# Expert weight units that hold half of a phase's contraction for all four experts of a quad

### What is the reference?

```python
def grouped_moe(h, router_w, router_bias, w1, w3, w2):
    ...
    _, e_idx = lax.top_k(jnp.where(e_mask, sel, -jnp.inf), TOP_K)   # 2 of 32
    gate = jnp.take_along_axis(scores, e_idx, axis=1)
    gate = gate / jnp.sum(gate, axis=-1, keepdims=True)
    ...
    def expert_block(args):
        xb, e = args
        return (jax.nn.silu(xb @ w1[e]) * (xb @ w3[e])) @ w2[e]
    ...
```

### Which lines change?

A unit now holds half of a phase's contraction for all four experts, in four transfers of 512 KB, where it held the whole of the phase for two experts in two transfers of 1 MB. In the source each partition's run of 8 KB is cut into two of 4 KB, one for each of the phase's two units. TensorE waits for one unit at a time, in the middle of a phase too, and frees it after its half; in the second projection (`down`) the halves of the contraction become the outer loop and the halves of the output the inner one. The semaphore counts double with the transfers.

```diff
--- before.py
+++ after.py
@@ -1229,23 +1229,24 @@
             assert all(ring.newest[(slot0 + u) % RING] <= n0 + u - RING for u in range(RING))
             for i in range(FIRST_QUADS):
                 for u in range(UNITS):
-                    ring.add(("moe", layer, i, u), None, 8, 512, loads=2)
+                    ring.add(("moe", layer, i, u), None, 8, 512, loads=QUAD)
 
             def load_experts(sp):
-                def half(u, j, expert):
-
-                    phase = u // 2
+                def quarter(u, j, expert):
+
+                    phase, part = divmod(u, 2)
                     w = A[("exp_w1", "exp_w3", "exp_w2")[phase // 2]][layer]
                     k, n = (4, 512) if phase < 4 else (2, D)
                     rows = slice((phase % 2) * k * P, (phase % 2 + 1) * k * P)
                     at = slice(expert, expert + 1) if isinstance(expert, int) else bass.ds(expert, 1)
-                    source = w[at, rows, :].rearrange("a (p k) n -> p (a k) n", p=P)
-                    return ring_buffer[:, (slot0 + u) % RING, j * 2048:(j + 1) * 2048].rearrange("p (k n) -> p k n", k=k), source
+                    ks = slice(part * k // 2, (part + 1) * k // 2)
+                    source = w[at, rows, :].rearrange("a (p k) n -> p a k n", p=P)[:, :, ks, :].rearrange("p a k n -> p (a k) n")
+                    return ring_buffer[:, (slot0 + u) % RING, j * 1024:(j + 1) * 1024].rearrange("p (k n) -> p k n", k=k // 2), source
 
                 def load(u, j, i, expert):
                     if j == 0:
                         sp.wait_ge(weights_used, n0 + u - RING + 1 + UNITS * i)
-                    to, source = half(u, j, expert)
+                    to, source = quarter(u, j, expert)
                     sp.dma_start(to, source).then_inc(weights_landed[(slot0 + u) % RING], 16)
 
                 def load_more(u, j, i, expert, live):
@@ -1253,20 +1254,20 @@
                         sp.wait_ge(weights_used, n0 + UNITS * (FIRST_QUADS - 2) + RING + u + 1)
                     if j == 0:
                         sp.wait_ge(more_used, m0 + u + 1 + UNITS * i)
-                    to, source = half(u, j, expert)
+                    to, source = quarter(u, j, expert)
                     sp.dma_start(to, source, cond=(live > 0)).then_inc(more_landed[(slot0 + u) % RING], 16)
 
                 for u in range(UNITS):
-                    for j in range(2):
-                        load(u, j, 0, 2 * (u % 2) + j)
+                    for j in range(QUAD):
+                        load(u, j, 0, j)
                 sp.wait_ge(table_ready, 2 * layer + 1)
 
                 def load_quad(i):
                     expert = [sp.value_load(order[0:1, bass.ds(QUAD * i + j, 1)], min_val=0, max_val=N_EXPERTS - 1)
                               for j in range(QUAD)]
                     for u in range(UNITS):
-                        for j in range(2):
-                            load(u, j, i, expert[2 * (u % 2) + j])
+                        for j in range(QUAD):
+                            load(u, j, i, expert[j])
 
                 with sp.Fori(1, FIRST_QUADS - 1) as i:
                     load_quad(i)
@@ -1281,13 +1282,12 @@
                         expert = [sp.value_load(table[0:1, 0, a], min_val=0, max_val=N_EXPERTS - 1) for a in at]
                         live = [sp.value_load(table[0:1, 1, a], min_val=0, max_val=1) for a in at]
                         for u in range(UNITS):
-                            for j in range(2):
-                                b = 2 * (u % 2) + j
-                                load_more(u, j, i, expert[b], live[b])
+                            for j in range(QUAD):
+                                load_more(u, j, i, expert[j], live[j])
                     with sp.Else():
                         sp.wait_ge(more_used, m0 + RING + UNITS * i)
                         for slot in range(RING):
-                            sp.drain().then_inc(more_landed[slot], 64)
+                            sp.drain().then_inc(more_landed[slot], 128)
                         sp.drain().then_inc(more_used, UNITS)
                 sp.wait_ge(more_used, m0 + RING + UNITS * MORE_QUADS)
                 load_quad(FIRST_QUADS - 1)
@@ -1341,20 +1341,22 @@
 
                     slot = (slot0 + u) % RING
                     if freed is more_used:
-                        pe.wait_ge(more_landed[slot], 64 * MORE_QUADS * layer + 32 * (u // RING + 1) + 64 * i)
+                        pe.wait_ge(more_landed[slot], 128 * MORE_QUADS * layer + 64 * (u // RING + 1) + 128 * i)
                     else:
-                        pe.wait_ge(weights_landed[slot], base[slot] + 32 * (u // RING + 1) + 64 * i)
-                    return [ring_buffer[:, slot, j * 2048:(j + 1) * 2048] for j in range(2)]
+                        pe.wait_ge(weights_landed[slot], base[slot] + 64 * (u // RING + 1) + 128 * i)
+                    return [ring_buffer[:, slot, j * 1024:(j + 1) * 1024] for j in range(QUAD)]
 
                 def up(i, u0, phase, tokens, bank, ready, freed=weights_used, one=None):
 
-                    halves = [w.rearrange("p (k n) -> p k n", k=4) for h in range(2) for w in unit(i, u0 + 2 * phase + h, freed or one or weights_used)]
                     for k in range(4):
+                        if k % 2 == 0:
+                            parts = [w.rearrange("p (k n) -> p k n", k=2)
+                                     for w in unit(i, u0 + 2 * phase + k // 2, freed or one or weights_used)]
                         for j in range(QUAD):
                             c = slice(SLOTS * j, SLOTS * j + SLOTS)
-                            ins = pe.matmul(ps[c, bank, :], tokens[:, 4 * phase + k, c], halves[j][:, k, :],
+                            ins = pe.matmul(ps[c, bank, :], tokens[:, 4 * phase + k, c], parts[j][:, k % 2, :],
                                             start=(phase == 0 and k == 0), stop=(phase == 1 and k == 3))
-                            if freed is not None and k == 3 and (j == 1 or j == 3 and phase == 0):
+                            if freed is not None and j == 3 and (k == 1 or k == 3 and phase == 0):
                                 ins.then_inc(freed, 1)
                             if one is not None and k == j == 0:
                                 ins.then_inc(one, 1)
@@ -1372,20 +1374,20 @@
                     ins.then_inc(p_turned, 1)
 
                 def down(i, phase, tokens, banks, freed=weights_used, one=None):
-                    halves = [w.rearrange("p (k n) -> p k n", k=2) for h in range(2) for w in unit(i, 8 + 2 * phase + h, freed or one or weights_used)]
-                    for half, bank in enumerate(banks):
-                        for k in range(2):
+                    for k in range(2):
+                        parts = unit(i, 8 + 2 * phase + k, freed or one or weights_used)
+                        for half, bank in enumerate(banks):
                             for j in range(QUAD):
                                 c = slice(SLOTS * j, SLOTS * j + SLOTS)
                                 ins = pe.matmul(ps[c, bank, :], tokens[:, 2 * phase + k, c],
-                                                halves[j][:, k, half * 512:(half + 1) * 512],
+                                                parts[j][:, half * 512:(half + 1) * 512],
                                                 start=(phase == 0 and k == 0), stop=(phase == 1 and k == 1))
                                 if one is not None and half == k == j == 0:
                                     ins.then_inc(one, 1)
-                                if freed is not None and half == k == 1 and (j == 1 or j == 3 and phase == 0):
+                                if freed is not None and half == 1 and j == 3 and (k == 0 or phase == 0):
                                     ins.then_inc(freed, 1)
-                        if phase:
-                            ins.then_inc(y_ready, 1)
+                            if phase and k:
+                                ins.then_inc(y_ready, 1)
 
                 def combine(b, weights, values, opens=False, freed=weights_used):
                     if opens:
```

### Where does the old version spend its time?

The page is one execution under the profiler, slowest core; times in us unless marked ns, Lnnn a source line. Parts: engine busy times, 40 slices in busy tenths (PEclk is TensorE's granted clock), DMA queues, the critical chain, the costliest instruction groups (busy, mean ns, idle before and its releaser), DMA issues. The chain is left out here.

```text
span 2131.2 us, 23074 instructions
## 1 busy us (share of the span) xinstructions
PE 1744.6 (82%) x9294; PEld 1015.3 (48%) x9295; DVE 495.7 (23%) x1196; ACT 222.5 (10%) x534; POOL 92.8 (4%) x125
## 2 busy tenths in 40 slices
PE   5999977867556577876666659899999999999998
PEld 3754543322222154322222216757885586668853
DVE  1213462111011035411111016851000203420001
ACT  1002121000000021000000002321000212110000
POOL 1001001000000001920000000000000000000000
PEclk9999999988888789988888879999999999999999
DMA  9969259999999985999999994144325434124330
GB/s 362 404 239 369 113 205 409 421 421 422 422 422 422 405 335 236 414 406 421 422 422 422 421 408 174 40 158 145 134 98 205 168 123 153 40 89 158 119 138 20
DMA packets 122668, 581.16 MB, mean 273 GB/s; under 512 B 10820, under 2 KB 15272, under 8 KB 67160
## 3 DMA queue, kind: packets, MB, share of 16 engines
q1 hardware_dynamic: 120416, 573.92, 67.2%
q10 hardware_dynamic: 1064, 3.17, 0.4%
q0 software_dynamic: 1104, 2.86, 0.4%
HBM read 578.88 MB, written 1.05 MB: 272 GB/s over the span
## 5 line engine op out<-in xcount | busy, mean ns | idle before, releaser
L1355 PE MATMUL ps<-ring_buffer,arena 128*32 128x512 f32 x2048 | 303.2, 749 | 181.1 <-DMA ring_buffer<-in_exp_w 178.4
L1912 PE MATMUL ps<-hT,ring_buffer 128*128 128x256 f32 x1408 | 306.8, 380 | 4.3 <-issue 2.6
L1912 PEld LDWEIGHTS ps<-hT,ring_buffer 128*128 128x128 f32 x1408 | 266.7, 190 | 44.1 <-issue 6.4
L1355 PEld LDWEIGHTS ps<-ring_buffer,arena 128*32 128x32 f32 x2048 | 80.1, 134 | 391.0 <-issue 331.1
L1380 PE MATMUL ps<-ring_buffer,arena 128*32 128x512 f32 x1088 | 151.5, 708 | 96.6 <-DMA ring_buffer<-in_exp_w 85.6
L1920 PE MATMUL ps<-ring_buffer,arena 128*128 128x512 f32 x352 | 154.2, 595 | 3.0 <-DVE arena L1953 1.9
L1380 PEld LDWEIGHTS ps<-ring_buffer,arena 128*32 128x32 f32 x1088 | 40.2, 128 | 196.8 <-issue 185.2
L1551 DVE TENSOR_TENSOR arena<-arena,ps 128x512 f32<-128x512 f32 x18 | 19.1, 1063 | 412.2 <-PE ps L1355 412.2
L1920 PEld LDWEIGHTS ps<-ring_buffer,arena 128*128 128x128 f32 x352 | 65.9, 190 | 90.4 <-issue 87.7
L1953 DVE TENSOR_TENSOR arena<-arena,ps 128x256 f32<-128x256 f32 x44 | 18.5, 421 | 292.9 <-ACT arena L1947 292.9
L2451 PE MATMUL ps<-hT,ring_buffer 128*128 128x256 f32 x384 | 84.4, 380 | 2.0 <-issue 1.0
(11 more groups left out here) (508 smaller groups left out, 1554.8 us busy)
## 6 DMA issues: line engine op xcount, KB each, us to landing
ring_buffer<-in_exp_w SPq DMA_DIRECT2D x384, 1024.0 KB, 18.7
ring_buffer<-in_ffn_w SPq DMA_DIRECT2D x30, 2048.0 KB, 8.4
ring_buffer<-in_ada_w SPq DMA_DIRECT2D x24, 2048.0 KB, 12.7
ring_buffer<-in_c_w_in SPq DMA_DIRECT2D x8, 2048.0 KB, 8.8
ring_buffer<-in_attn_w_in SPq DMA_DIRECT2D x6, 2048.0 KB, 15.7
ring_buffer<-in_ab_w_in SPq DMA_DIRECT2D x3, 2048.0 KB, 18.3
ring_buffer<-in_ffn_w SPq DMA_DIRECT2D x6, 1024.0 KB, 7.8
ring_buffer<-in_attn_w_o SPq DMA_DIRECT2D x2, 2048.0 KB, 12.8
```

Of the source, the lines that this page charges most:

```text
L1355: ins = pe.matmul(ps[c, bank, :], tokens[:, 4 * phase + k, c], halves[j][:, k, :], start=(phase == 0 and k == 0), stop=(phase == 1 and k = ...
L1912: ins = pe.matmul(ps[:, f % 8, i * S:(i + 1) * S], w[:, k, j * P:(j + 1) * P], hT[:, k, :], start=(k == 0), stop=(k == KD - 1))
```

### How fast was the old version?

| | us |
|---|---|
| time, median of 3 | 2134.47 |
| time of the profiled execution | 2133.07 |
| its span | 2131.2 |
| PE busy (matmul) | 1744.6 (82%) |
| DVE busy | 495.7 (23%) |
| ACT busy | 222.5 (10%) |

### What happened to the run time?

Run time went up by 0.65%.

The changed kernel takes 2146.58 us (median of 5 runs, 2145.88 to 2151.04) against 2132.42 us for the kernel before, measured with it: the ratio is 1.0065, 95% interval 1.0051 to 1.0079. It is 14 us slower, in the upper half of the predicted range, on the side of 0.5% to which the prediction gave 0.35.

A forecast was written before the change was run, and what follows sets the result against it. The prediction took the expert weight stream through the DMA engines to bound both expert stages. It summed 2134.5 + 12 (shorter runs) - 3 (earlier frees) - 5 (stage ends) to about 2139 us, range 2122 to 2160.

The forecast's parts named there:

- The expert stream sets the pace in both expert stages: Both expert stages: weight transfers fill the DMA engines at 422 GB/s, 954 us, while TensorE is busy 34.68 of 54 us.
- 4 KB runs cost 12 us: Expert weight stream: 4 KB runs move 417 GB/s against 422, so the expert bytes take 966 us, 12 more.
- the strongest way to slower: Rival, expert stream: alternate 4 KB pieces move 408 GB/s, 987 us, 33 more, about 2160 us; slower overall had 0.35.
- Issuing does not bind: Expert transfers: 512 KB lasts about 1.24 us, a transfer waits 18.7 us from issue to landing; no cost expected.
- Finer waits and frees give back 3 + 5 us: Expert stages: earlier slot frees give back 3 us, matmuls run before each stage's last transfer wait 5 us.
- the shorter end of a stage: End of each expert stage: about half the last 32 matmuls run before the last transfer wait, saving 2.5 us.
- The sum, 2139 us: Whole kernel: 2134.5 + 12 - 3 - 5 gives about 2139 us, no change to speak of; within 0.5% had 0.47.

### Why the prediction came out as it did

The change cuts the expert weights' contiguous runs from 8 to 4 KB, doubles the transfers, and lets TensorE wait and free in halves of a phase. **The main cause of the slowdown is the run length: with 4 KB runs the DMA engines move 410 GB/s where they moved 422, always busy. With the runs halved alone, in transfers of 1 MB as before, the kernel took 2156.73 us, 24.4 above the 2132.29 of the kernel before.** The smaller transfers and the finer waits and frees together gave 10.2 of it back (2156.73 to 2146.58), and 14 us were left.

- *The expert stream sets the pace in both expert stages.* Right. The steady rate fell by 3%, TensorE was busy 35 of 54 us in a steady stretch after as before, and the stages grew.
- *4 KB runs cost 12 us.* Right in kind, half of the size; this is the term that failed. The forecast took 417 GB/s from a stretch of 5 us in which the feed-forward's second matrix arrives in 4 KB runs. The expert stream runs at 410: 982 us in place of 954 for the 402.7 MB, 28 us. With the runs halved alone the two expert stages grew by 26.6 us and the kernel by 24.4, as the gap between the stages was 3.7 shorter in that profile, at a higher clock. An 8 KB packet took 312 ns, two of 4 KB take 328. In the stretch that the forecast used, a 4 KB packet took 159 ns, against 164 in the expert stream; no run shows why. What the forecast named as the strongest way to slower, 408 GB/s, is nearly the rate that came, but not for its reason: pieces that lie side by side in memory ran at 410 as well as alternate ones.
- *Issuing does not bind.* Right for the steady rate, which is 410 GB/s with 384 transfers and with 768, and wrong for the time. With 4 KB runs and nothing but the transfers cut from 1 MB to 512 KB the kernel took 2166.04 us, 9.3 more (10.6 when each is taken against the kernel before on its own chip). Less is under way: 14.4 us from issue to landing at 410 GB/s are 5.9 MB, against 18.3 us and 7.5 MB. That this smaller lead is what makes the stream fall short at the stages' ends and at some quad changes is a reading of the windows; it was not tried by itself, and some 3 us of the 9 lie outside the stages, in a gap where the clock differed.
- *Finer waits and frees give back 3 + 5 us.* Right in kind. With whole-phase waits and frees put back into the changed kernel it took 2163.26 us, 16.7 more, twice the 8 forecast. But part of that only mends what the smaller transfers had cost: in one window of 20 us early in the first stage the rate is 408 GB/s in the changed kernel and 337 with whole-phase waits, yet with whole-phase waits and 1 MB transfers it was 393, and 400 in the kernel before. Finer waits and smaller transfers taken together gave 10.2 us, close to the 8. Within that the shorter end of a stage was foreseen well: 1.92 us of matmuls after the last wait for a transfer in place of 5.04 to 5.08, some 3.1 us for each stage where 2.5 were forecast.
- *The sum, 2139 us.* The terms were +12 and -8. They measure +24.4 for the runs and -10.2 for transfers, waits and frees together, 14 in all. Step by step the 10.2 are +9.3 for the transfers, -2.8 between two kernels that differ in what a unit holds (2166.04 and 2163.26, whose runs overlap, on two chips), and -16.7 for the finer waits and frees. The miss is thus nearly all in the one term of the runs, 12 us too low; that the transfers were put at nothing did little harm, since the give-back was too low beside it, and that is luck. +4.5 us was forecast, +14 measured, inside the range, whose upper end came from the rival of 408 GB/s.

The Trainium skill, "DMA: Bandwidth & Descriptors", section "Why small descriptors are slow (HBM only)", states a fixed overhead of about 3 cycles per packet beside 32 bytes moved in a cycle. By that an estimate for 8 KB is 259 cycles in one packet and 262 in two, 1.2% or about 11 us of the 954. The trace agrees in the direction and not in the size: 312 against 328 ns is 5%, and the rate fell by 3%.

Why a packet of 4 KB takes more than half the time of one of 8 KB was not settled.

### What carries over to other kernels?

A stream that already keeps the DMA engines busy can pay for a cut of its contiguous runs even between 8 and 4 KB: 3% of its rate here, and it paid as much where the run was whole in memory and parted only in the slot. Finer units still gave 10 us here, net of their smaller transfers. So a cut that refines the waits and frees and leaves each run whole on both sides would be worth a try; none was tried. Price a rate from a stretch as long and as loaded as the one it is to be used for: the burst of 5 us gave 417 GB/s, the stream runs at 410.

### What did the runs show of the hardware?

- Transfers of 512 KB over partitions 0 to 63 and 64 to 127 in turn, with 8 KB runs, moved 228 GB/s at a DMA share of 1.02, where transfers over all 128 partitions move 422; a packet took 589 ns in place of 312, and the kernel 2911 us. The Trainium skill, "SBUF — State Buffer", section "Can I just issue two DMAs to hit both halves?", says that two transfers to the two halves serialize and that only one over all 128 partitions reaches every port; this run agrees, at 54% of the full rate.
- With 4 KB packets the sync engine spends its time handing the transfers over: the median issue of an expert transfer lasts 944 ns over the kernel after, against 333 ns before, and its waits for free slots from 300 to 1310 us fall to some 100 us, where those on the two expert matmul lines alone were 498.6 + 229.0 us before. It is not the number of transfers that does it: with 4 KB runs in transfers of 1 MB, as many as before, an issue lasted 2222 ns. The waits of the sync engine in the kernel after (us, times, longest):

```profile
SPq L1250 <- PE ps L1357: 96.2, 50, 34.3
...
SPq L1250 <- PE ps L1382: 0.4, 1, 0.4
```

- The gap between the two expert stages, the same work in every kernel, goes with the granted clock over it: 48.2 and 47.8 us at a mean clock of 0.89 (the kernel before, and 4 KB runs in 512 KB transfers), 44.5 in both kernels with 0.96 (4 KB runs in 1 MB transfers, and whole-phase waits put back), 43.4 with 1.00 (the kernel after); each is a mean over stretches at the two levels of 2.4 and 1.2 GHz. So the 4.8 us that the kernel after gained in the gap go with the clock. With one profile for each kernel it can't be told whether the change has a part in that.
